# Sample queries with tokens as weights, first loads of two stages issued in the norm stage, and one block of projections moved to the last prompt tile

**Profile.** One profiled execution on the slowest core, in us unless ns is written; L12 is line 12 of the kernel. 1 busy time (PEld: TensorE's weight loads), 2 busy tenths in 40 slices (PEclk: granted clock), 3 DMA queues, 4 the chain that ended last, 5 costly groups with the idle time before them and its releaser, 6 DMA issues. The chain is left out here.

```text
span 2836.4 us, 31368 instructions
## 1 busy us (share of the span) xinstructions
PE 2640.2 (93%) x11706; PEld 1462.7 (52%) x11706; DVE 1928.7 (68%) x3926; ACT 831.6 (29%) x1363; POOL 48.4 (2%) x65
## 2 busy tenths in 40 slices
PE   7987999899999999999999998799999868999988
PEld 5743444454544545454545454554555546676653
DVE  4309899996797989897989998218995014454442
ACT  4222223322323233323333423412121433221210
POOL 0000000000000000000000000010000100000000
PEclk9998999999999999999999999899999989999999
DMA  7111111111111111110101011042324849453307
GB/s 212 35 37 34 45 42 39 35 44 38 41 42 31 41 35 36 31 44 29 44 26 44 23 40 34 5 164 83 105 98 126 228 185 306 157 183 104 130 30 31
DMA packets 212168, 215.33 MB, mean 76 GB/s; under 512 B 76208, under 2 KB 198704, under 8 KB 208368
## 3 DMA queue, kind: packets, MB, share of 16 engines
q1 hardware_dynamic: 203824, 153.13, 18.9%
q0 software_dynamic: 7072, 60.18, 6.8%
q10 hardware_dynamic: 1120, 0.00, 0.1%
HBM read 157.56 MB, written 55.72 MB: 75 GB/s over the span
## 5 line engine op out<-in xcount | busy, mean ns | idle before, releaser
L787 PE MATMUL attn_ps_r<-xnT,early 128*128 128x424 f32 (+2 forms) x2464 | 993.4, 543 | 30.5 <-ACT early L638 15.7
L115 DVE TENSOR_SCALAR_CACHE_REDUCE early<-early 128x384 uint8<-128x384 f32 (+13 forms) x462 | 681.8, 1476 | 11.5
L787 PEld LDWEIGHTS attn_ps_r<-xnT,early 128*128 128x128 f32 x2464 | 443.1, 191 | 441.9 <-issue 424.3
L1095 PE MATMUL samp_ps_r<-xnT,early 128*128 128x424 f32 (+1 forms) x800 | 286.8, 521 | 6.2 <-PEq L89 6.2
L657 ACT ACTIVATE attn_probT<-attn_ps_p 128x512 f32<-128x512 f32 (+1 forms) x288 | 151.8, 571 | 405.4 <-PE attn_ps_p L832 405.3
L1662 PE MATMUL merge_ps_y<-merge_w_out,merge_merged 128*128 128x512 f32 (+1 forms) x544 | 235.0, 592 | 1.2 <-DVE merge_merged L1791 1.2
L1095 PEld LDWEIGHTS samp_ps_r<-xnT,early 128*128 128x128 f32 x800 | 152.5, 191 | 138.2 <-issue 137.6
L715 DVE SCALAR_TENSOR_TENSOR early<-attn_relu,early 128x512 f32<-128x512 f32 (+3 forms) x266 | 182.1, 685 | 30.9 <-ACT attn_relu L674 3.4
L638 ACT ACTIVATE early<-attn_ps_r 128x424 f32<-128x424 f32 (+1 forms) x130 | 67.9, 523 | 427.2 <-PE attn_ps_r L787 425.9
L817 PE MATMUL attn_ps_s<-kT,qT 64*128 64x512 f32 (+3 forms) x640 | 162.9, 588 | 26.0 <-DVE early L744 19.0
L832 PE MATMUL attn_ps_p<-ident,prob 128*128 128x128 f32 x1088 | 155.7, 282 | 25.5 <-ACT prob L693 25.4
(11 more groups left out here) (236 smaller groups left out, 2309.7 us busy)
## 6 DMA issues: line engine op xcount, KB each, us to landing
rest_t<-early SPq DMA_DIRECT2D x144, 212.0 KB, 1.9
early<-in_w_in SPq DMA_DIRECT2D x104, 256.0 KB, 3.4
early<-in_x_prompt SPq DMA_DIRECT2D x16, 512.0 KB, 3.9
merge_x<-in_x_prompt SPq DMA_DIRECT2D x8, 1024.0 KB, 5.0
out_y_prompt<-merge_y POOLq DMA_DIRECT2D x16, 512.0 KB, 5.0
rest_t<-early SPq DMA_DIRECT2D x36, 208.0 KB, 2.1
merge_ga<-rest_t SPq DMA_DIRECT2D x7, 1024.0 KB, 10.8
merge_gc<-rest_t SPq DMA_DIRECT2D x7, 1024.0 KB, 9.5
```

Of the source, the lines that this page charges most:

```text
L115: self.v.done(self.nc.vector.tensor_scalar(self.hits, self.x, limit, None, op, ALU.add, accum_out=self.count))
L787: ins = nc.tensor.matmul(ps_r[:, 0:width], w_rest[:, n % 2, k, :], c.xnT[:, k, t0:t0 + width], start=(k == 0), stop=(k == KC - 1))
L1095: ins = nc.tensor.matmul(ps_r[:, i % 2, 0:width], w_rest[:, (slot0 + j) % 2, k, :], c.xnT[:, k, t0:t0 + width], start=(k == 0), stop=(k == ...
```

**Timings so far.**

| what | value |
|---|---|
| median of 3 runs | 2839.86 us |
| the profiled execution's own time | 2838.16 us |
| its span | 2836.4 us |
| TensorE busy (matmul) | 2640.2 us, 93% |
| VectorE busy | 1928.7 us, 68% |
| ScalarE busy | 831.6 us, 29% |
| mean granted TensorE clock | 0.977 |

**Reference program.**

```python
def layer(x, norm_gain, w_in, conv_w, w_up_conv, w_up_attn, w_out, conv_prev, attend):
    xn = rmsnorm(x, norm_gain)
    h = jnp.einsum('btd,dn->btn', xn, w_in)
    cb, cc, cu, cz, q, k, v, az, iq, ik, iw, gc, ga = split_cols(h)
    ...
    y_attn = attend(q, k, v, iq, iw, ik) * jax.nn.silu(az)
    m = (jax.nn.sigmoid(gc) * jnp.einsum('btc,cd->btd', y_conv, w_up_conv)
         + jax.nn.sigmoid(ga) * jnp.einsum('bta,ad->btd', y_attn, w_up_attn))
    x = x + jnp.einsum('btd,de->bte', m, w_out)
...
def sample_attention(q, k_new, v_new, qi, wi, kidx_new, cache_k, cache_v, cache_kidx, page_table):
    kidx_past = cache_kidx[page_table].reshape(DB, past, IDX_DIM)
    kidx_all = jnp.concatenate([kidx_past.astype(kidx_new.dtype), kidx_new], axis=1)
    sel = indexer_select(qi, wi, kidx_all, q_pos, min(TOPK_MAX, L // 4))
    ...
```

**Change tried.**

- Norm stage: the 64 sample tokens are the stationary operand and 512 query columns the moving one, in two runs of 8 steps; the rows are then transposed to the layout of before. Before, each of 8 blocks of weights was stationary and the 64 tokens moved.
- The first two weight blocks of prompt attention (`w_first`), the page table with its row numbers (`tabled`, `c.rows`) and the first half of the way of the sample tokens' indexer weights through DRAM (`iw_out`) are moved to the norm stage. Prompt attention's own `load(0)` and `load(1)` and the sample stage's copies of this work are gone.
- `REST_LOADS`: T = 2 takes one block (none before), T = 15 two (three before), T = 16 one (none before). The sample stage has 9 blocks instead of 10, and one instead of two before its first gathered keys are used.
- T = 16: the block goes in equal shares into the four chunks of the first head group and the first chunk of each later one; `invert` and `normalise` for the tile before come inside the first group instead of ahead of it.

```diff
-REST_LOADS = [0, 0, 0, 1, 1, 1, 1, 2, 2, 2, 2, 2, 3, 3, 3, 3, 0]
+REST_LOADS = [0, 0, 1, 1, 1, 1, 1, 2, 2, 2, 2, 2, 3, 3, 3, 2, 1]
...
+                    if k == 9:
+                        for q in range(QT):
+                            sp.dma_start(table[q::QT, :], a["page_table"].rearrange("b j -> j b"),
+                                         allow_slow_non_contiguous=True).then_inc(tabled, 16)
...
+                sp.wait_ge(evacuated, N)
+                for b in range(DB):
+                    sp.dma_start(a["iw_scratch"][b].rearrange("h t -> t h"), iws[b * DT:(b + 1) * DT, :],
+                                 allow_slow_non_contiguous=True).then_inc(iw_out, 16)
+
+                sp.wait_ge(normed, N)
+                for n in range(2):
+                    sp.dma_start(c.w_rest[:, n], win[:, :, O_IQ + n * P:O_IQ + (n + 1) * P]).then_inc(w_first, 16)
...
-                act.wait_ge(q_sampled, 1)
-                for g in range(8):
-                    nc.scalar.activation(c.qs[:, g // 4, g % 4, :], ps_kv[:, 0, ST * g:ST * (g + 1)], ACT.Copy,
-                                         scale=1.0 if g < 4 else c.q_scale[:, g - 4:g - 3])
+                def keep_sampled(kind):
+                    act.wait_ge(s_done, kind + 1)
+                    nc.scalar.activation(s_rows[:, kind, :], ps_kv[0:ST, kind, :], ACT.Copy).then_inc(s_kept, 1)
+
+                def keep_sampled_turned(kind):
+                    act.wait_ge(s_turned, kind + 1)
+                    for g in range(4):
+                        nc.scalar.activation(c.qs[:, kind, g, :], ps_kt[:, kind, g, 0:ST], ACT.Copy,
+                                             scale=c.q_scale[:, g:g + 1] if kind else 1.0)
...
+                v.done(nc.vector.tensor_scalar(c.rows[:], table[:], float(QT), None, ALU.mult))
+                v.done(nc.vector.tensor_tensor(c.rows[:], c.rows[:], quarter[:, 1:2].to_broadcast([P, DB]), ALU.add))
...
+                def sampled(kind):
+
                     for k in range(KC):
-                        last = nc.tensor.matmul(ps_kv[:, 0, g * ST:(g + 1) * ST], w[:, k, :], c.xsT[:, k, :],
+                        last = nc.tensor.matmul(ps_kv[0:ST, kind, :], c.xsT[:, k, :], w_q[kind][:, k, :],
                                                 start=(k == 0), stop=(k == KC - 1))
-                last.then_inc(q_sampled, 1)
+                    last.then_inc(s_done, 1)
+
+                def turn_sampled(kind):
+                    pe.wait_ge(s_kept, kind + 1)
+                    for g in range(4):
+                        last = nc.tensor.transpose(ps_kt[:, kind, g, 0:ST], s_rows[:, kind, g * P:(g + 1) * P],
+                                                   c.ident[0:ST, 0:ST])
+                    last.then_inc(s_turned, 1)
+
+                pe.wait_ge(evacuated, N)
+                pe.wait_ge(w_idx_in, 16)
+                sampled(0)
+                for g in range(4):
+                    queries(g)
+                pe.wait_ge(k_kept, N)
+                turn_sampled(0)
+                pe.wait_ge(w_att_in, 16 * G * NKV)
+                sampled(1)
+                for g in range(4, 7):
+                    queries(g)
+                turn_sampled(1)
+                queries(7)
...
+        if T == NT:
+
+            chunks = len(self.att[T])
+            wide = [1] * chunks + ([1] + [0] * (chunks - 1)) * G + [0]
...
-                load(0)
-                load(1)
...
-                    if T >= 2 and not plan.idx[T]:
-                        keep_inverse()
+                    if T > NT:
+                        keep_inverse()
...
+                            if T == NT and g == 0 and ch == 1:
+                                keep_inverse()
...
-                    if T >= 2:
+
+                    def normalise():
...
+                    if T >= 2 and T != NT:
+                        normalise()
...
+                        if T == NT and g == 0:
+                            normalise()
...
-                    if T >= 2 and not plan.idx[T]:
+                    if T > NT:
                         invert()
...
+                            if T == NT and g == 0 and ch == 1:
+                                invert()
...
-        RESTS = [NCH * n for n in (2, 3, 6, len(loads) - 1, len(loads))]
+        RESTS = [NCH * n for n in (1, 2, 5, len(loads) - 1, len(loads))]
...
-                for q in range(QT):
-                    sp.dma_start(table[q::QT, :], a["page_table"].rearrange("b j -> j b"),
-                                 allow_slow_non_contiguous=True).then_inc(tabled, 16)
...
-                pool.wait_ge(rowed, 1)
...
-                for b in range(DB):
-                    act.dma_start(a["iw_scratch"][b].rearrange("h t -> t h"), c.iws[b * DT:(b + 1) * DT, :],
-                                  allow_slow_non_contiguous=True).then_inc(iw_out, 16)
-                keep_rest(0, NCH)
-                act.wait_ge(iw_out, 16 * DB)
...
-                keep_rest(NCH, RESTS[0])
+                keep_rest(0, RESTS[0])
```

More of the change, by code:

```diff
@@ L181, in stage_norm @@
         zeros = m.sb("zeros", [P, 4 * LEAD])
+        table = m.sb("table", [P, DB], I32)
+        quarter = m.sb("quarter", [P, 2], I32)
+        iws = m.sb("iws", [ST, NI])
         ps_t = m.psum("ps_t", [P, 2, KC, P])
@@ L185, in stage_norm @@
         ps_q = ps_t[:].rearrange("p a k t -> p (a k t)").rearrange("p (n t) -> p n t", n=4)
+        s_rows = xn[0:ST, :, 0:4 * P]
         w_q = [c.prob[:, s].rearrange("p v (k n) -> p (v k) n", k=KC // 2) for s in range(2)]
         (gain_in, wk_in, w_idx_in, w_att_in, leads, iotas, cleared, ident_made, zeroed, squared, meaned, rooted, normed,
-         turned, kept, projected, evacuated, k_turned, k_kept, q_done, q_kept, q_sampled, own, own_act) = [m.sem(n) for n in (
+         turned, kept, projected, evacuated, k_turned, k_kept, q_done, q_kept, own, own_act, s_done, s_kept, s_turned,
+         w_first, tabled, iw_out) = [m.sem(n) for n in (
             "gain_in", "wk_in", "w_idx_in", "w_att_in", "leads", "iotas", "cleared", "ident_made", "zeroed", "squared",
             "meaned", "rooted", "normed", "turned", "kept", "projected", "evacuated", "k_turned", "k_kept", "q_done",
-            "q_kept", "q_sampled", "own", "own_act")]
+            "q_kept", "own", "own_act", "s_done", "s_kept", "s_turned", "w_first", "tabled", "iw_out")]
         x_ready = [m.sem(f"x_ready{s}") for s in range(XBUF)]
@@ L264, in _ @@
                 sp.wait_ge(leads, 32)
+                sp.wait_ge(tabled, 16 * QT)
+                sp.wait_ge(w_first, 32)
+                sp.wait_ge(iw_out, 16 * DB)
             @block.gpsimd
@@ L272, in _ @@
                 nc.gpsimd.iota(keys, [[1, S]], base=P - S, channel_multiplier=-1).then_inc(iotas, 1)
+                nc.gpsimd.iota(quarter[:, 0:1], [[0, 1]], base=0, channel_multiplier=1).then_inc(iotas, 1)
             @block.scalar
@@ L311, in _, with keep_queries @@
                         keep_keys(k - 4)
-                for g in range(8):
+                def keep_queries(g):
                     act.wait_ge(q_done, g + 1)
@@ L316, in _ @@
                                          scale=1.0 if g < 4 else c.q_scale[:, g - 4:g - 3]).then_inc(q_kept, 1)
-                act.wait_ge(q_sampled, 1)
-                for g in range(8):
-                    nc.scalar.activation(c.qs[:, g // 4, g % 4, :], ps_kv[:, 0, ST * g:ST * (g + 1)], ACT.Copy,
-                                         scale=1.0 if g < 4 else c.q_scale[:, g - 4:g - 3])
+                def keep_sampled(kind):
[6 more added lines that the diff above has]
+                                             scale=c.q_scale[:, g:g + 1] if kind else 1.0)
+                keep_sampled(0)
+                for g in range(4):
+                    keep_queries(g)
+                keep_sampled_turned(0)
+                keep_sampled(1)
+                for g in range(4, 7):
+                    keep_queries(g)
+                keep_sampled_turned(1)
+                keep_queries(7)
             @block.vector
@@ L351, in evacuate @@
                     v_to, iw_to = ((c.v[:, t * P:(t + 1) * P], c.iw[:, t * NI:(t + 1) * NI]) if t < NT else
-                                   (c.vs[:], c.iws[:]))
+                                   (c.vs[:], iws[:]))
                     dve.wait_ge(projected, t + 1)
@@ L369, in _ @@
                         evacuate(k - 3)
-                dve.wait_ge(iotas, 1)
+                dve.wait_ge(iotas, 2)
                 v.done(nc.vector.tensor_copy(c.keypos[:], keys))
+                v.done(nc.vector.tensor_scalar(quarter[:, 1:2], quarter[:, 0:1], 3, None, ALU.bitwise_and))
+                dve.wait_ge(tabled, 16 * QT)
+                v.done(nc.vector.tensor_scalar(c.rows[:], table[:], float(QT), None, ALU.mult))
+                v.done(nc.vector.tensor_tensor(c.rows[:], c.rows[:], quarter[:, 1:2].to_broadcast([P, DB]), ALU.add))
```

(15 more changed lines are left out.)

**Outcome.** Change in run time: -0.47%.

The changed kernel takes 2825.64 us (median of 5 runs, 2824.02 to 2826.66) against 2839.0 us for the kernel before on the same chip: ratio 0.9953, 95% interval 0.994 to 0.9965, so 13.4 us less. The forecast was 2823 us with a range of 2811 to 2834.

A forecast was written before the change was run, and what follows sets the result against it. TensorE was taken to set the pace where the change acts, with VectorE sharing the lead in the prompt tiles. The terms -3.5 - 29.5 + 11 - 1 + 6 = -17 gave 2823 us, range 2811 to 2834.

The forecast's parts named there:

- The norm stage's tail: End of norm stage: wait of 7.98 us for first weights shrinks to near 3.7, new query form adds 0.8; net -3.5 us.
- +0.8: Norm stage: eight sample runs (13.8 us) become two 512-column runs (14.2 us) and a few transposes, about 0.8 us more.
- Tile 2: Prompt tile 2 receives a block and, with some 3 us of stalls, needs 58.5 us instead of 47.6: +11.
- Tile 15: Prompt tile 15 loses a block, but VectorE works 149.99 of 160.10 us in one chain: only -1 us.
- Tile 16: Last prompt tile: the new block fills its waits, part of it done before VectorE is ready; it grows by 6 us.
- The sample stage: Start of the sample stage: it loses one of two blocks that took 59.00 us, so -29.5 us.
- The gather: Sample stage: the gather starts 11 us earlier, landing near 1864 us, just ahead of the shorter prelude's end near 1867.
- The sum: Whole kernel: the terms of norm stage, sample stage and tiles 2, 15 and 16 add to -17 us, giving 2823 us.

**Why the prediction was right, and where its terms were off.**

The main cause of the outcome is one block of projections that left the start of the sample stage, where TensorE had nothing to hide it behind, for the last prompt tile, where it fills waits. The sample stage's first stretch went from 58.96 to 30.76 us (-28.2), and tile 16, up to the sample stage's first matmul, grew by 7.5. With that block alone put back the kernel took 2838.88 us, the time of the kernel before: without the block, all other parts of the change, gains and losses, sum to nothing.

- **The norm stage's tail, forecast -3.5: measured -3.2.** The wait for attention's first weights, 7.98 us, became the barrier's 3.77 (the forecast's 3.7 for it came without a row of the kernel before). That the sample queries' new form brings no time was part of the forecast (+0.8): with the old form put back the stretch took 60.24 us instead of 60.51. A run of 16 matmuls with 512 moving columns took 7.08 us with the 64 tokens stationary and 7.09 with 128 query columns stationary. The Trainium skill, "TensorE: Matmul & The Clock Gate", Part 2, "Step-by-step: what each phase is for", has one moving column enter the array in each cycle, so that columns and not the stationary width set the time. The two rows agree that the width does not count; the rate of one column in a cycle they do not show: in float32, 8 steps of 512 columns took 7.08 us at a granted clock of 1.00, some 4 cycles of 2.4 GHz for a column.
- **Tile 2, forecast +11: measured +11.1 over tiles 2 and 3.** Tile 2 had waits and a low clock (0.81) to lend, but only some 16 us for a block of 28.3: its window grew by 12.2, from 47.6 to 59.8 us. The next tile gave back 1.6 (68.97 and 67.40 us), most of it because its first eight score matmuls now ran at full speed (1.99 us instead of 3.15), and the tiles ahead took 0.5 longer. The step from clock and busy time to free room was sound: 33.57 us at 0.81 is 27 us at full clock, 55.3 with the block, and TensorE was busy for 55.45 us at a granted clock of 1.00.
- **Tile 15, forecast -1: measured -0.9, and 0.3 when tested alone.** TensorE was 95% busy there, and yet a third of its filler could go without making it shorter: VectorE works 149 of 159 us in one chain of search steps. With tile 2's block put back into tile 15 the kernel took 2816.68 us, 9.0 us less than the changed one: this part of the change is a plain loss, and two thirds as large as the whole gain.
- **Tile 16, forecast +6: measured +7.5.** Two things are summed in it, which the forecast did not part: the block itself costs 11.2 us, so that 17 of its 28 are hidden, and the new order saves 3.7 without the block. The room was there: in the kernel before TensorE was busy for 62.20 of this tile's 80.60 us, at a granted clock of 0.86. With the block there and the old order put back, the kernel took 6.6 us more, since TensorE waited 4.63 us for VectorE's reciprocal and came back at half speed.
- **The sample stage, forecast -29.5: measured -28.2.** The forecast took half of two blocks, 29.5 us. But the block that is left keeps the slow start behind the barrier (granted clock 0.60 in its first 5.9 us, 1.00 in the rest) and took 30.8 us, so what went was a block at full clock: 28.2 us, the 28.3 that the forecast had worked out and did not use in its sum. The gather was forecast to land 3 us ahead of the block's end and did, by 3.1; that this margin fits is in part luck, as the landing and the block's end both came about 1 us later than forecast, counted from the stage's start. The gather's start was forecast 11 us earlier and came 9.2 earlier, and the early page table is not all of it: with the page table read late again, the gather kept 5.6 of these 9.2 us, TensorE waited 2.00 us for it and the kernel took 2.5 us more. The likely cause of the 5.6 is that eight stores of single elements, which had run beside the page table's loads, were moved too (VectorE waited 9.93 us for the table with them and 4.38 without); no run moved them alone.
- **The sum, forecast -17: measured -13.4 (-11.5 between the two traces).** Of the 5.5 us that the traces differ from the forecast, 2.8 are the terms of tile 16 and the sample stage's start, and 3.2 come after the first use of the gathered keys, where the forecast had nothing; small ones against them make the rest. That tail took 939.8 us before, 943.0 after and between 941.5 and 944.0 in five edits of the changed kernel. Two places, with the same matmuls and the same wait ahead of them in both traces, make up 3.1 of the 3.2 us, and the other shifts nearly cancel: in a run of projection matmuls that begins 52.5 us after the first use of the keys the granted clock over 30.8 us was 1.00 before and 0.95 after (1.65 us), and 32 matmuls of the merge stage, behind a wait of 8 us for VectorE, took 10.33 us before and 11.76 after (1.4 us; granted clock 0.86 and 0.75). Why the clock was lower is not shown. The first loss is missing with tile 2's block put back into tile 15 and with no block in tile 16; the second stands in all five edits (11.61 to 11.71 us), but of the kernel before there is one trace only. By the medians the forecast is off by 3.6 us and not 5.5, as the profiled execution of before was 0.8 us below its median and that of after 1.0 above.

**What to carry to other kernels.**

Put filler where the engine that would run it waits, and take it only from where that engine sets the end: a tile in which TensorE is 95% busy may still be timed by VectorE's chain, and then nothing comes back (0.3 us for a block of 28). A stage's first work should need nothing from the stage itself: loads and small tables that can be fetched a stage earlier cost a wait at each barrier otherwise, and slow transfers of single elements may hold up those beside them, which no run here tested alone. At a seam, let the work that needs no result of the other engine go first; a wait there also costs the slow restart after it (with the old order of tile 16, a wait of 4.63 us went with 6.6 us more in all).

**What the runs showed of the hardware that was not expected.**

After nearly the same idle time TensorE's clock may or may not fall. Windows of the kernel after (the wait ahead of attention, then the first 16 matmuls) and of the run with the page rows in the sample stage:

```profile
170.60:174.40 3.80, 0.04 (x2) 0.06 (x1) 0.03 (x1) 0.69 (x1) 0.00 (x0) 0.83 0.00 0
174.40:184.30 9.90, 9.83 (x16) 3.99 (x16) 0.48 (x2) 0.03 (x1) 0.00 (x0) 0.72 0.00 0
```

```profile
169.90:173.60 3.70, 0.01 (x1) 0.03 (x1) 0.00 (x0) 0.69 (x1) 0.00 (x0) 1.00 0.00 0
173.60:180.80 7.20, 7.11 (x16) 2.94 (x16) 0.52 (x2) 0.05 (x1) 0.00 (x0) 1.00 0.00 0
```

With about 3.7 us of idle TensorE in both, the granted clock fell to 0.72 on average in one (a mix of 1.2 and 2.4 GHz) and stayed at 2.4 GHz in the other, and the same 16 matmuls took 9.86 and 7.11 us. Among the six traces of kernels that load attention's first weights in the norm stage it fell in four (after 3.8 to 4.5 us) and held in two (3.7 and 3.8 us). After the same 3.77 us it fell in the changed kernel and held in the one without a block in tile 16 (9.86 and 7.11 us). A difference of 2.7 us between two single traces can therefore be such a draw and need not be an effect of a change.
